# Recurrent mixer of a decoder trunk: the turned inverse in the other half of the partitions, four 64x64 corners

### What is the reference?

```python
def step(S, inp):
    r_t, w_t, k_t, v_t, a_t, b_t = inp
    Sa = jnp.einsum('bhij,bhj->bhi', S, a_t)
    S = S * w_t[:, :, None, :] + Sa[..., None] * b_t[:, :, None, :] + v_t[..., None] * k_t[:, :, None, :]
    return S, jnp.einsum('bhij,bhj->bhi', S, r_t)
...
mean = jnp.mean(y, axis=-1, keepdims=True)
var = jnp.mean(jnp.square(y - mean), axis=-1, keepdims=True)
y = (y - mean) * lax.rsqrt(var + GN_EPS)
y = y.reshape(Bsz, T, A_WIDTH) * lnx_w.astype(f32) + lnx_b.astype(f32)
bonus = jnp.sum(rh * kh * r_k.astype(f32), axis=-1, keepdims=True) * vh
y = y + bonus.reshape(Bsz, T, A_WIDTH)
return (y * g.astype(f32)).astype(r.dtype)
```

### Which lines change?

Tt and Nt become one tile TN with two planes. For a unit in partition half c2 the inverse stays in half c2 and the turned inverse lies in the other half; the plane is 1 - c2 for both. X4 and X5 (`level`) write the other half of the partitions; T4 and N4 go out in one loop, four 64x64 products to a tile, one for each quarter of the array; X5 waits for both sums; the sum of N5 is written to Xf in two half-partition instructions; UT is four products of 64 columns to a tile in place of two of 128; U is four ScalarE copies of 64 partitions in place of one of 128. VectorE's order ahead of the halves changes: C11 of the next pair comes between two and two of the side sums, `variance` comes ahead of `rates`, and `inverse_deviation` is split in two and put beside C22 and C12 instead of behind `receive`. On ScalarE `yroot` comes ahead of the copy C21.

```diff
+        def inverse(c2, m):
+            return TN[rows_of(c2), 1 - c2, m, :]
+        def inverse_turned(c2, m):
+            return TN[rows_of(1 - c2), 1 - c2, m, :]
...
+            def level(g, m):
+                for c2 in range(2):
+                    mm = pe.matmul(units(0)[rows_of(1 - c2), m % GM, :], G[rows_of(c2), m, 0, :], inverse(c2, m), start=True, stop=True)
+                return mm
...
-                for m in ms:
-                    mm = by_half(units(1), m % GM, Nt[:, m, :], Xf[:, m % GM, :])
-                mm.then_inc(PM["T4"], 1)
...
                 for m in ms:
-                    mm = by_half(units(2), m % GM, Xf[:, m % GM, :], Nt[:, m, :])
-                mm.then_inc(PM["N4"], 1)
+                    x = m % GM
+                    for c2 in range(2):
+                        r = 1 - c2
+                        t4 = pe.matmul(units(1 + r)[rows_of(c2), x, :], inverse_turned(c2, m), Xf[rows_of(r), x, :], start=True, stop=True)
+                    for c2 in range(2):
+                        r = 1 - c2
+                        n4 = pe.matmul(units(1 + r)[rows_of(r), x, :], Xf[rows_of(r), x, :], inverse_turned(c2, m), start=True, stop=True)
+                t4.then_inc(PM["T4"], 1)
+                n4.then_inc(PM["N4"], 1)
                 gap(p, g, 1)
-                pe.wait_ge(PV["T4"], n + 1)
+                pe.wait_ge(PV["TN"], 2 * n + 2)
...
                 for m in ms:
-                    wide = pp[:, 3 + m % GM // 4, :].rearrange("p (m n) -> p m n", n=P)
-                    mm = by_half(wide, m % 4, Nt[:, m, :], TT[:, m, 0:2, :].rearrange("p a n -> p (a n)"), P)
+                    for cross in range(2):
+                        for c2 in range(2):
+                            out = units(3 + c2)[rows_of(1 - c2 if cross else c2), m % GM, :]
+                            mm = pe.matmul(out, Xf[rows_of(c2), m % GM, :], TT[rows_of(c2), m, cross, :], start=True, stop=True)
                 mm.then_inc(PM["UT"], 1)
...
-                act.activation(TT[:, g * GM:(g + 1) * GM, 0:2, :].rearrange("p m a n -> p m (a n)"),
-                               bank2(3).rearrange("p (m n) -> p m n", n=P), ACT.Copy).then_inc(PA["U"], 1)
+                for cross in (1, 0):
+                    for c2 in range(2):
+                        act.activation(TT[rows_of(c2), g * GM:(g + 1) * GM, cross, :], units(3 + c2)[rows_of(1 - c2 if cross else c2)],
+                                       ACT.Copy).then_inc(PA["U"], 1)
...
-                    pair_copy_to(p + 1, "C21")
                     if p:
                         yroot(p - 1)
+                    pair_copy_to(p + 1, "C21")
...
-                side_sums(LEAD_UNITS + 2 * p)
                 if p + 1 < PAIRS:
+                    side_sums(LEAD_UNITS + 2 * p, ("S1", "S3"))
                     pair_add(p + 1, "C11")
+                    side_sums(LEAD_UNITS + 2 * p, ("S2", "S4"))
                     invert(p)
                     decay_sums(p + 1)
+                    if p:
+                        variance(p - 1)
                     rates(p + 1)
                     if p:
-                        variance(p - 1)
+                        inverse_deviation(p - 1, 0)
                     pair_add(p + 1, "C22")
+                    if p:
+                        inverse_deviation(p - 1, 1)
                     pair_add(p + 1, "C12")
                     keys(p + 1)
                     receive(p + 1)
-                    if p:
-                        inverse_deviation(p - 1)
                     bonus_weights(p + 1)
                     norms(p + 1)
```

More of the change, by code:

```diff
@@ L350, in phase_rwkv @@
         G = k.sb("G", [P, M, 2, CH])
-        Tt = k.sb("Tt", [P, M, CH])
-        Nt = k.sb("Nt", [P, M, CH])
+        TN = k.sb("TN", [P, 2, M, CH])
         Xf = k.sb("Xf", [P, GM, CH])
@@ L403, in phase_rwkv @@
         PV = sems("dve", "kadd kk cs ka kf radd rk2 vadd kmax rp kn kt pl Kh rt at b bt Bh bonus G UP step nb "
-                         "Xf T4 N4 N5 diag E RH S0 Sf Y vm vc Yv Yp Yn Yl Yb Yg")
+                         "Xf TN N5 diag E RH S0 Sf Y vm vc Yv Yp Yn Yl Yb Yg")
         mu = ROWS["mu_a"][0]
@@ L498, in pair_sum, with rows_of @@
         def pair_sum(i):
-            return (Tt, Tt, Nt)[i][:, M // 2 * (i % 2):M // 2 * (i % 2) + M // 2, :].rearrange("p m n -> p (m n)").rearrange("p (k n) -> p k n", k=HK)
+            return TN[:, i // 2, M // 2 * (i % 2):M // 2 * (i % 2) + M // 2, :].rearrange("p m n -> p (m n)").rearrange("p (k n) -> p k n", k=HK)
+        def rows_of(c2):
+            return slice(c2 * CH, (c2 + 1) * CH)
+        def inverse(c2, m):
+            return TN[rows_of(c2), 1 - c2, m, :]
+        def inverse_turned(c2, m):
+            return TN[rows_of(1 - c2), 1 - c2, m, :]
         def stage_product(p):
@@ L624, in _ @@
                 sp.wait_ge(blank, 2 * p + 2)
-                for src, dst in ((blocks_t, Tt), (blocks_n, Nt)):
+                for src, place in ((blocks_t, inverse), (blocks_n, inverse_turned)):
                     for b in range(2 * BLOCKS):
-                        rows, cols = b * GRID, b % BLOCKS * GRID
-                        sp.dma_start(dst[rows:rows + GRID, :, cols:cols + GRID],
+                        rows, cols = b % BLOCKS * GRID, b % BLOCKS * GRID
+                        sp.dma_start(place(b // BLOCKS, slice(0, M))[rows:rows + GRID, :, cols:cols + GRID],
                                      src[b * M:(b + 1) * M, :, :].rearrange("m s t -> s m t")).then_inc(inv_in, 16)
@@ L891, in chunks @@
                     for m in ms:
-                        mm = by_half(units(0), m % GM, G[:, m, 0, :], Tt[:, m, :])
+                        mm = level(g, m)
                     mm.then_inc(PM["X4"], 1)
@@ L921, in chunks @@
                 pe.wait_ge(PV["Xf"], 2 * n + 2)
-                pe.wait_ge(PV["N4"], n + 1)
                 for m in ms:
-                    mm = by_half(units(2), m % GM, Xf[:, m % GM, :], Nt[:, m, :])
+                    for c2 in range(2):
+                        mm = pe.matmul(units(2)[rows_of(c2), m % GM, :], Xf[rows_of(1 - c2), m % GM, :], inverse_turned(c2, m),
+                                       start=True, stop=True)
                 mm.then_inc(PM["N5"], 1)
                 gap(p, g, 3)
-                pe.wait_ge(PV["N5"], n + 1)
+                pe.wait_ge(PV["N5"], 2 * n + 2)
                 pe.wait_ge(PA["Z0"], 2 * p + 2)
@@ L931, in chunks @@
                 for m in ms:
-                    wide = pp[:, 3 + m % GM // 4, :].rearrange("p (m n) -> p m n", n=P)
-                    mm = by_half(wide, m % 4, Nt[:, m, :], TT[:, m, 0:2, :].rearrange("p a n -> p (a n)"), P)
+                    for cross in range(2):
+                        for c2 in range(2):
+                            out = units(3 + c2)[rows_of(1 - c2 if cross else c2), m % GM, :]
+                            mm = pe.matmul(out, Xf[rows_of(c2), m % GM, :], TT[rows_of(c2), m, cross, :], start=True, stop=True)
                 mm.then_inc(PM["UT"], 1)
                 gap(p, g, 4)
-                pe.wait_ge(PA["U"], n + 1)
+                pe.wait_ge(PA["U"], 4 * n + 4)
                 for j in range(g * GJ, (g + 1) * GJ):
@@ L979, in chunks @@
                         for m in (GM + i, GM + i + 1):
-                            mm = by_half(units(0), m % GM, G[:, m, 0, :], Tt[:, m, :])
+                            mm = level(1, m)
                         if i + 2 == 2 * GJ:
@@ L1297, in pair_weight_sums @@
                     pool.wait_ge(PM["UT"], 2 * p - 2)
-                    pool.wait_ge(PV["N5"], 2 * p - 2)
+                    pool.wait_ge(PV["N5"], 4 * p - 4)
                 pool.wait_ge(wt_in[1], 16 * p + 16)
@@ L1316, in _ @@
                     pool.wait_ge(PM["UT"], 2 * p)
-                    pool.wait_ge(PV["N5"], 2 * p)
-                for x in (Tt, Nt):
-                    pool.memset(x[:, :, :], 0.0).then_inc(blank, 1)
+                    pool.wait_ge(PV["N5"], 4 * p)
+                for r in range(2):
+                    pool.memset(TN[:, r, :, :], 0.0).then_inc(blank, 1)
         @block.vector
@@ L1530, in variance, with inverse_deviation @@
                 dve.tensor_scalar(y_out[:, :], bank2(0 if p + 1 < PAIRS else 5), 1.0 / HEAD, GN_EPS, ALU.mult, ALU.add).then_inc(PV["Yv"], 1)
-            def inverse_deviation(p):
+            def inverse_deviation(p, h):
                 dve.wait_ge(PA["yroot"], p + 1)
-                dve.reciprocal(y_out[:, :], y_out[:, :]).then_inc(PV["Yp"], 1)
+                dve.reciprocal(half(y_out, h), half(y_out, h)).then_inc(PV["Yp"], 1)
             def finish(p):
-                dve.wait_ge(PV["Yp"], p + 1)
+                dve.wait_ge(PV["Yp"], 2 * p + 2)
                 dve.tensor_tensor(Y[:, :], Y[:, :], y_out[:, :], ALU.mult).then_inc(PV["Yn"], 1)
@@ L1580, in chunks @@
                 if n:
-                    dve.wait_ge(PM["N5"], n)
+                    dve.wait_ge(PM["UT"], n)
```

(17 more changed lines are left out.)

### What did one profiled run look like?

The page is one execution under the profiler, slowest core; times in us unless marked ns, Lnnn a source line. Parts: engine busy times, 40 slices in busy tenths (PEclk is TensorE's granted clock), DMA queues, the critical chain, the costliest instruction groups (busy, mean ns, idle before and its releaser), DMA issues. The chain is left out here.

```text
span 2606.4 us, 37958 instructions
## 1 busy us (share of the span) xinstructions
PE 2514.8 (96%) x16103; PEld 1378.0 (53%) x16103; DVE 1204.3 (46%) x1951; ACT 541.4 (21%) x887; POOL 97.5 (4%) x96
## 2 busy tenths in 40 slices
PE   9999999999999999999999999999998999999996
PEld 5645556554556454755445976644456544443342
DVE  4555475656574757562586634365334211111013
ACT  3221322223131314111111454411000000000002
POOL 1000100000000000000000000000000000000002
PEclk9999999999999999999999999999998999999998
DMA  4111212121212121222424823153244699999997
GB/s 149 50 37 38 63 46 67 43 67 43 65 28 79 33 76 25 67 60 73 154 69 114 305 93 102 57 196 117 96 183 181 261 387 427 427 427 386 428 427 301
DMA packets 215190, 407.17 MB, mean 156 GB/s; under 512 B 65010, under 2 KB 166892, under 8 KB 202732
## 3 DMA queue, kind: packets, MB, share of 16 engines
q1 hardware_dynamic: 187008, 334.33, 35.3%
q10 hardware_dynamic: 22396, 49.94, 5.2%
q0 software_dynamic: 5616, 20.45, 2.1%
HBM read 329.60 MB, written 68.78 MB: 153 GB/s over the span
## 5 line engine op out<-in xcount | busy, mean ns | idle before, releaser
L3131 PE MATMUL own_pp<-moe_ring,own_xT 128*128 128x512 f32 (+1 forms) x608 | 241.4, 597 | 2.6 <-DVE own_xT L3270 2.6
L3131 PEld LDWEIGHTS own_pp<-moe_ring,own_xT 128*128 128x128 f32 (+1 forms) x608 | 93.9, 171 | 110.9 <-issue 107.4
L3302 DVE COPY own_hidT<-own_pp 128x512 f32<-128x512 f32 x23 | 15.9, 691 | 291.5 <-PE own_pp L3140 291.5
L3154 PE MATMUL own_pp<-moe_ring,own_hidT 128*64 128x512 f32 (+1 forms) x384 | 127.1, 594 | 0.8 <-DVE own_hidT L3302 0.8
L720 PE MATMUL rwkv_pp<-mix_hT,rwkv_side_raw 128*128 128x512 f32 x240 | 115.6, 616 | 6.0 <-DMA rwkv_side_raw<-w_in 3.1
L2883 PE MATMUL out_pp<-moe_ring,mix_hT 128*128 128x512 f32 x256 | 117.2, 609 | 3.3 <-DVEq L173 3.3
L651 PE MATMUL rwkv_pp<-mix_hT,rwkv_wt_kv 128*128 128x512 f32 x256 | 113.3, 595 | 0.0
L720 PE MATMUL rwkv_pp<-rwkv_TS,rwkv_side_sum 128*128 128x512 f32 x240 | 109.9, 601 | 1.5 <-DVE rwkv_side_zx L1386 1.5
L720 PE MATMUL rwkv_pp<-rwkv_TS,rwkv_side_raw 128*128 128x512 f32 x240 | 110.6, 603 | 0.0
L1619 DVE TENSOR_TENSOR rwkv_Sf<-rwkv_pp,rwkv_LY 128x64 f32<-128x64 f32 x128 | 28.7, 225 | 161.3 <-PE rwkv_pp L970 161.3
L2239 PE MATMUL attn_pp<-att_yC,attn_wp 128*128 128x512 f32 x224 | 100.7, 597 | 0.0
(11 more groups left out here) (481 smaller groups left out, 4492.4 us busy)
## 6 DMA issues: line engine op xcount, KB each, us to landing
moe_ring<-moe_w SPq DMA_DIRECT2D x54, 2048.0 KB, 26.0
mix_yAB<-moe_w SPq DMA_DIRECT2D x18, 2048.0 KB, 25.3
mix_hT<-moe_w SPq DMA_DIRECT2D x16, 2048.0 KB, 26.7
rwkv_side_raw<-w_in SPq DMA_DIRECT2D x20, 1024.0 KB, 5.4
s_y<-mix_yAB SPq DMA_DIRECT2D x24, 512.0 KB, 11.6
moe_ring<-moe_w ACTq DMA_DIRECT2D x6, 2048.0 KB, 8.6
s_y<-own_yo ACTq DMA_DIRECT2D x23, 512.0 KB, 10.3
rwkv_wt_kv<-w_in SPq DMA_DIRECT2D x16, 512.0 KB, 4.4
```

The lines of the kernel that those rows point to most:

```text
L3131: mm = pe.matmul(pp[at, bank, :], xT[n % 2][:, kt, at], weights(w, n, h)[0][:, kt, :], start=kt == 0, stop=kt == KT - 1)
L3154: mm = pe.matmul(pp[at, 6 + c, :], hidT[:, j, at], weights("w2", n, h)[0][:, j, c * HALF:(c + 1) * HALF], start=j == 0, stop=j == FF // P - 1)
L3302: dve.tensor_copy(hidT[:, :, :].rearrange("p k s -> p (k s)"), pp[:, 4, :]).then_inc(hidT_s, 1)
```

### How long did it take before?

| | before |
|---|---|
| time, median of 3 runs | 2608.19 us (2607.8 to 2608.89) |
| profiled execution, its own time | 2608.26 us |
| its span | 2606.4 us |
| PE (TensorE matmul) busy | 2514.8 us, 96% |
| DVE (VectorE) busy | 1204.3 us, 46% |
| ACT (ScalarE) busy | 541.4 us, 21% |
| granted TensorE clock, mean | 0.984 |

### What happened to the run time?

Run time went down by 1.1%.

The changed kernel takes 2577.78 us (median of four runs, 2574.14 to 2581.11), the kernel before 2608.06 us (four runs, 2607.8 to 2608.89). The ratio is 0.9886, 95% interval 0.9874 to 0.9897: about 30 us less, between 27 and 33.

A forecast was written before the change was run, and what follows sets the result against it. The prediction took TensorE to bound the mixer, so work and waits removed there come off almost one for one: 15 + 3 + 13.8 - 4, about 28 us less, giving 2580 us, range 2566 to 2594.

The forecast's parts named there:

- UT: Last products with the inverse, in four quarters at 32 ns each: 16.6 us in place of 31.4, 15 us less.
- T4 and N4: Both groups in four quarters: 16 us saved over 16 halves, only 3 us kept because TensorE then waits for VectorE.
- The order: VectorE's reciprocal moved beside C22 and C12: nearly all 13.8 us of TensorE waits go, late C22 costs 4 us.
- The strongest way to a slower kernel: Waits at X5, for U's copies and C22 add over 2 us a half: 2616 us; chance of slower 0.04.

### Why was the prediction right?

Main cause. The mixer is bound by TensorE (busy 1063 of 1090 us before), and the change takes 30.6 us from the mixer. 12.9 us come because the last products with the inverse (UT) run as 64-column products in all four quarters of the array. 13.5 us come because VectorE's new order takes waits off TensorE and with them two falls of its clock: 9.6 us between X4 and T4 (the first two groups of the first block level), 0.8 us ahead of the gate's product (lora_g), 3.1 us of clock. 3.7 us come because the products T4 and N4 share the four quarters. With UT put back to 128 columns the kernel took 2591.2 us, 13.5 us more than the changed one; with only the new order the old kernel took 2594.2 us, 13.2 us less than before. The forecast was 28 us less (2580 us), the time 30.3 us less.

- UT, forecast 15 us less: 12.9 us. The price was taken from another group that already runs in four quarters (LY), 32 ns a product; UT's products took 36 ns (18.6 us over 512). LY runs 64 products in a row, UT 32, and the start and end of a row weigh more in a short one: 32 products took 1.16 us, 64 took 2.04 us.
- T4 and N4, forecast 16 us saved on TensorE, of which 3 us stay because TensorE then waits longer for VectorE's sums: right in mechanism and size. Against the old kernel with only the new order, the stretch from T4 to the side product M1 fell from 32.45 to 18.65 us, 13.8 us, and 10.1 us of it came back between X5 and the side product M6, so 3.7 us stay; with T4 and N4 in two loops in the changed kernel 2.2 us of 11.1 us were lost. TensorE arrives earlier at M6 and at lora_g and waits for VectorE's sums C11 and bonus. With C11 moved ahead of two other VectorE steps in the second half, its wait vanished and the kernel took 2569.4 us, 8.4 us less than the changed one. That the bonus sums hold up lora_g in the first half (3.4 us of waits where it was 0.7) is read from the waits alone.
- The order, forecast 13.8 us less and 4 us back, 9.8 us in all: right in sum, by two errors that cancel. The waits for the bonus weights and for Xf, 11.0 us, are gone, but the stretch that held them shrank by 9.6 us only over six pairs: TensorE next waits 0.43 us a pair (2.6 us) for ScalarE's shifted v, while T4, which now follows the head sums without a wait, starts 0.2 us a pair (1.2 us) ahead of their recorded end. The earlier C11 of the next pair gained nothing in sum: its 2.8 us went to a wait of 2.7 us of M3 for the sum C22, behind the first half of the reciprocal, which the forecast had put at up to 4 us; the stretch ahead of X4 takes 418.8 us before and after.
- The clock, not in the forecast: before, in two of six pairs TensorE ran T4 and N4 at a granted clock of 0.53 and 0.54 after waiting 0.99 and 0.83 us, which cost 1.55 us each (3.56 against 2.01 us); with the new order it stays full there, in all traces. That is 3.1 us, which the forecast owes to luck; it more than made up for the 2.1 us that UT fell short. One execution of the kernel before was traced, so how often the clock falls in its others is not shown. The Trainium skill (TensorE: Matmul & The Clock Gate, Part 1) says that the default state is throttled and that activity releases the throttle; the trace agrees in that both falls stand right behind idle time, and shows that a wait of this size brings one only in some pairs.
- The strongest way to a slower kernel that the forecast named, waits for both sums at X5, for four copies of U and for a late C22: X5 never waited (M1 to X5 is 29.2 and 29.3 us for the first and the second halves of the eight pairs, before and after), the copies fit under the side product M4, and only C22 cost its 2.7 us.

### What carries over to other kernels?

Where TensorE is the bound, price a faster group of products by a group that already runs that way, and then look at which wait ends next behind it: here four quarters saved 13.8 us in T4 and N4 and kept 3.7, until one VectorE instruction was moved. Products of 64x64 should be ordered so that the four quarters come in turn: two kinds of products, each of which uses two quarters, took 1.09 us in one loop and 1.84 us in two. A long VectorE instruction (a reciprocal of 6.55 us) belongs in halves into idle time, and taking a wait from TensorE may give back clock as well as the wait.

### What did the runs show of the hardware that was not expected?

- Two quarters or four. T4 and N4, 32 products of 64x64 a half, took 2.01 us as two groups in the same two quarters, 1.80 to 1.84 us as two groups in two different pairs of quarters, and 1.07 to 1.09 us with all four quarters in turn. The 0.17 us between the first two come from the seam: the second group starts 0.76 us behind the first in place of 0.98, while the first still runs. The Trainium skill (TensorEngine Tiling (Array Packing), Tiling Modes) has four independent tiles of 64x64; the trace agrees, with 34 ns a product (1.09 us over 32) against 63 ns. The Trainium skill (TensorEngine Tiling (Array Packing), Restrictions and Gotchas) says that different row tiles cannot access the same PSUM bank at the same time; the traces show no price for it here: the 32 records of T4 start within 0.93 us whether the two input halves write one bank (before) or one each (T4 and N4 in two loops).
- A wait that costs nothing. Behind the scan steps of the first half, X4 of the second half now runs in the quarters that the state products leave free, so TensorE reaches the next step early and waits: 8.6 us for Sf in all, before 1.8 us. The stretch from the first to the last scan product, summed over the eight first halves, takes 60.34 us after and 60.65 us before: the round trip through VectorE sets it, and a longer wait in the list is no loss.
- Half the partitions, the same time. The four ScalarE copies of 64x512 took 2.44 us, 0.61 us each, where a copy of 128x512 takes 0.60 us; the one copy of 128x1024 that they replace took 1.02 us. The two VectorE sums of 64x512 took 1.40 us, one of 128x512 0.69 us.
